# Attention scores as four 64x64 matmuls on the four quadrants of the array, in a hybrid decoder block on 8 cores

## What was changed

The queries are kept dense, in `qT`, with the same layout by head as the keys. A call of `scores(t)` now covers two tiles, t and t + 2, with four matmuls: each takes 64 partitions of queries and keys and writes 64 partitions of output, so each names one quadrant of the array. Tile t sends its first head from rows 0 to 63 to output partitions 0 to 63 and its second from rows 64 to 127 to 64 to 127; tile t + 2 crosses over. Hence the heads of pairs 1 and 3 stand in swapped order, and `values` picks its columns through `head_cols`. There are four score banks instead of two. Four calls (0, 1, 4, 5) take the place of eight, the first waits for all keys, and parts of ga move into the places of the dropped calls. The memset of `q_blk` goes, two copies become one, and a pad (`conv_end`) keeps the tiles behind at or above the conv tiles' end.

```diff
+SCORE_BANKS = (4, 0, 5, 1)
...
-        q_blk = a("q_blk", [P, 2, J, 2, OWN])
+        qT = a("qT", [P, 2, J, OWN])
         ms = a("ms", [P, 2, T])
         prob = a("prob", [P, 4, T])
+        conv_end = a("conv_end", [P, 32])
...
-                        sp.wait_ge(s_mm, KT)
+                        sp.wait_ge(s_mm, KT // 2)
                         sp.wait_ge(max_ready, KT)
...
             act.wait_ge(qT_mm, 1)
-            act.wait_ge(q_zero, 1)
-            for hh in range(2):
-                rows_h = slice(hh * HD, (hh + 1) * HD)
-                copy(q_blk[rows_h, :, :, hh].rearrange("p h j t -> p j h t"),
-                     bank[rows_h, 7].rearrange("p (j h t) -> p j h t", j=J, h=2)).then_inc(q_blk_ready, 1)
+            act.wait_ge(bz_ready, 1)
+            copy(qT[:].rearrange("p h j t -> p j h t"),
+                 bank[:, 7].rearrange("p (j h t) -> p j h t", j=J, h=2)).then_inc(qT_ready, 1)
...
-                dve.wait_ge(s_mm, t + 1)
+                dve.wait_ge(s_mm, t // 4 * 2 + t % 2 + 1)
                 if t >= 2:
                     dve.wait_ge(exp_done, t - 1)
-                own.after(v.tensor_tensor_reduce(ms[:, t % 2], bank[:, 4 + t % 2], mask_sb[:], 1.0, LOW, ALU.add,
+                own.after(v.tensor_tensor_reduce(ms[:, t % 2], bank[:, SCORE_BANKS[t % 4]], mask_sb[:], 1.0, LOW, ALU.add,
...
-            dve.wait_ge(bz_ready, 1)
-            v.memset(q_blk[:], 0.0).then_inc(q_zero, 1)
...
+            def head_rows(hh):
+                return slice(hh * HD, (hh + 1) * HD)
+
             def scores(t):
 
-                pe.wait_ge(k_ready, t + 1)
                 if t == 0:
-                    pe.wait_ge(q_blk_ready, 2)
-                if t >= 2:
+                    pe.wait_ge(k_ready, KT)
+                    pe.wait_ge(qT_ready, 1)
+                if t >= 4:
                     pe.wait_ge(max_ready, t - 1)
-                q = q_blk[:, t // J, t % J].rearrange("p h t -> p (h t)")
-                pe.matmul(bank[:, 4 + t % 2], q, kT[:, t], start=True, stop=True).then_inc(s_mm, 1)
+                for tile, at in ((t, (0, 1)), (t + 2, (1, 0))):
+                    for hh in range(2):
+                        last = pe.matmul(bank[head_rows(at[hh]), SCORE_BANKS[tile % 4]],
+                                         qT[head_rows(hh), tile // J, tile % J], kT[head_rows(hh), tile],
+                                         start=True, stop=True)
+                last.then_inc(s_mm, 1)
...
             scores(0)
             scores(1)
             gate_parts("gc", 3, range(3, 4))
-            scores(2)
-            scores(3)
+            gate_parts("ga", 2, range(0, 1))
             turn_prob(0)
-            gate_parts("ga", 2, range(0, 1))
+            gate_parts("ga", 2, range(1, 2))
             scores(4)
             scores(5)
             turn_prob(1)
-            gate_parts("ga", 2, range(1, 2))
-            scores(6)
-            scores(7)
-            gate_parts("ga", 2, range(2, 3))
+            gate_parts("ga", 2, range(2, 4))
             turn_prob(2)
-            gate_parts("ga", 2, range(3, 4))
             pe.wait_ge(max_ready, KT)
...
+            def head_cols(head):
+
+                at = head ^ (head // 2 % 2)
+                return slice(at * OWN, (at + 1) * OWN)
...
-                        head = half * J + j
                         last = pe.matmul(turned(2)[half * OWN:(half + 1) * OWN, j],
-                                         pxT[:, c, head * OWN:(head + 1) * OWN], w[:, c % 2, half, j],
+                                         pxT[:, c, head_cols(half * J + j)], w[:, c % 2, half, j],
```

More of the change, by code:

```diff
@@ L277, in decoder_block @@
         k_rotated, k_ready = sem("k_rotated"), sem("k_ready")
-        q_ready, qT_mm, q_zero, q_blk_ready = sem("q_ready"), sem("qT_mm"), sem("q_zero"), sem("q_blk_ready")
+        q_ready, qT_mm, qT_ready = sem("q_ready"), sem("qT_mm"), sem("qT_ready")
         s_mm, max_ready, exp_done = sem("scores_mm"), sem("max_ready"), sem("exp_done")
```

## The computation

```python
def block(i):
    qb = lax.dynamic_slice_in_dim(qh, i * Q_BLOCK, Q_BLOCK, axis=3)
    s = jnp.einsum('bhmqd,bhmkd->bhmqk', qb, kh).astype(jnp.float32) * scale
    qpos = i * Q_BLOCK + jnp.arange(Q_BLOCK)
    mask = kpos[None, :] <= qpos[:, None]
    p = jax.nn.softmax(jnp.where(mask, s, NEG_INF), axis=-1)
    a = p[:, :, 0] - lam * p[:, :, 1]
    return jnp.einsum('bhqk,bhkd->bhqd', a.astype(vh.dtype), vh)
```

## Where the time went without the edit

| | |
|---|---|
| time, median of 3 runs | 420.95 us (420.95 to 421.66) |
| profiled execution: span of the slowest core | 411.8 us |
| spans of the 8 cores | 405.0 to 411.8 us |
| what lies around the span (median less span) | 9.1 us |
| TensorE busy / VectorE busy / ScalarE busy | 67% / 47% / 22% of the span |
| DMA | mean 313 GB/s, 128.79 MB |

### Its profile

How to read it: one execution, slowest core, us unless ns; L and a number is a source line. 1 busy time by engine, 2 the same in 40 slices (tenths; PEclk the granted TensorE clock), 3 DMA queues, 4 the chain that set the end, 5 groups by cost and what they waited for, 6 DMA issues and landing times.

```text
span 411.8 us, 3541 instructions; the slowest of 8 cores (405.0 to 411.8 us)
## 1 busy us (share of the span) xinstructions
PE 276.8 (67%) x1272; PEld 129.3 (31%) x1272; DVE 192.9 (47%) x476; ACT 92.6 (22%) x169; POOL 62.4 (15%) x70
## 2 busy tenths in 40 slices
PE   0899989999999999998426353508145543365554
PEld 0685256373336775434213111102011110011110
DVE  1636463734471002025731889487435444434454
ACT  2686533423445122010003011011000000000002
POOL 0000000000000000000720060604333312333200
PEclk9999999999999999999958595956686666666689
DMA  7999999998999999869899589999999999999992
GB/s 163 360 315 331 341 344 338 343 347 251 325 324 348 342 343 343 286 214 295 258 318 344 204 268 326 338 350 343 344 342 337 337 322 329 337 344 341 347 314 111
DMA packets 19602, 128.79 MB, mean 313 GB/s; under 512 B 2304, under 2 KB 2304, under 8 KB 5120
## 3 DMA queue, kind: packets, MB, share of 16 engines
q0 software_dynamic: 9504, 67.11, 48.2%
q1 hardware_dynamic: 9936, 61.44, 45.0%
q10 hardware_dynamic: 144, 0.00, 0.0%
HBM read 128.29 MB, written 0.26 MB: 312 GB/s over the span
## 4 chain that ended last, share of the span: by engine, by line
PE 41%; DMA 34%; DVE 11%; issue 5%; another core or an unknown queue 4%; ACT 3%; POOL 1%; POOLq 0%; DVEq 0%; SPq 0%; ACTq 0%
DMA uv<-in_experts,expert 22%; PE bank L926 10%; DMA ring<-in_weights 6%; PE bank L1187 6%; PE bank L947 5%; PE bank L949 5%; PE bank L948 5%; DMA uv<-in_experts,last_rows 4%; PE bank L1155 3%; DVE junk_d L879 2%; DMA xT_raw<-in_x_turned 2%; PE bank L1087 2%; PE bank L996 2%; PE bank L954 1%
## 5 line engine op out<-in xcount | busy, mean ns | idle before, releaser
L1187 PE MATMUL bank<-uv,spread 128*64 128x512 f32 x256 | 85.0, 823 | 97.8 <-DVE spread L890 97.5
L879 DVE CUSTOM_DVE_ANT_0 junk_d<-uv,bank 128x1024 bf16<-128x1024 f32 x64 | 78.1, 1221 | 74.2 <-DMA uv<-in_experts,expert 71.8
L394 POOL DMA_INDIRECT uv<-in_experts,expert x62 | 58.4, 942 | 320.2 <-DVE expert L821 195.5
L1187 PEld LDWEIGHTS bank<-uv,spread 128*64 128x64 f32 x256 | 22.7, 187 | 159.3 <-DVE spread L890 113.8
L926 PE MATMUL bank<-ring,xT_own 128*64 128x512 f32 x192 | 43.9, 599 | 0.0
L587 ACT ACTIVATE hid<-dots,rs 128x4 f32<-128x4 f32 (+2 forms) x20 | 5.9, 296 | 153.4 <-DVE dots L879 153.4
L947 PE MATMUL bank<-xT_hi,kw_hi 128*128 128x512 f32 x64 | 26.3, 411 | 14.4 <-DVE xT_lo L635 12.0
L949 PE MATMUL bank<-xT_hi,kw_lo 128*128 128x512 f32 x64 | 25.5, 398 | 0.0
L948 PE MATMUL bank<-xT_lo,kw_hi 128*128 128x512 f32 x64 | 25.4, 397 | 0.0
L420 ACT ACTIVATE k_rot<-bank 32x512 f32<-32x512 f32 x32 | 18.8, 588 | 23.0 <-PE bank L949 19.5
L926 PEld LDWEIGHTS bank<-ring,xT_own 128*64 128x64 f32 x192 | 12.6, 136 | 25.8 <-issue 23.8
(11 more groups left out here) (184 smaller groups left out, 302.9 us busy)
## 6 DMA issues: line engine op xcount, KB each, us to landing
ring<-in_weights SPq DMA_DIRECT2D x47, 1024.0 KB, 14.6
late<-in_weights SPq DMA_DIRECT2D x4, 1024.0 KB, 22.5
xT_raw<-in_x_turned SPq DMA_DIRECT2D x4, 512.0 KB, 10.4
x_sb<-in_x_tok SPq DMA_DIRECT2D x4, 512.0 KB, 15.7
ring<-in_weights SPq DMA_DIRECT2D x2, 512.0 KB, 8.4
uv<-in_experts,expert POOLq DMA_INDIRECT x62, 19.4
rope_sb<-in_rope_k SPq DMA_DIRECT2D x1, 512.0 KB, 17.8
rows_sb<-in_rows SPq DMA_DIRECT2D x1, 512.0 KB, 15.7
```

The lines of the kernel that those rows point to most:

```text
L394: pool.indirect_dma_start(out=dst, out_offset=None, in_=table, in_offset=bass.IndirectOffsetOnAxis(ap=rows, axis=0)).then_inc(landed, 16)
L879: v.tensor_tensor_reduce(junk_d[:], uv[:, s % GSLOTS, 0:D], xd, 1.0, 0.0, ALU.mult, ALU.add, accum_out=dots[:, s:s + 1]).then_inc(dot_done, 1)
L1187: last = pe.matmul(bank[half * OWN:(half + 1) * OWN, 1], w, uv[:, s % GSLOTS, D + half * HALF:D + (half + 1) * HALF], start=False, stop=s ...
```

## Timing with the edit

Change in run time: -0.43%.

The changed kernel takes 419.31 us (median of 20 runs) against 420.95 for the kernel before (20 runs of its own). The ratio of the two is 0.9957, with a 95% interval of 0.9942 to 0.9972: a gain of 1.8 us, between 1.2 and 2.4. The forecast was 419.8, a gain of 1.15.

The account below looks back on a forecast made before the run. TensorE was taken to bound attention, with VectorE's chain next: of 3.82 us saved on scores, 1.20 reach the products, the other parts nothing. Span 411.8 - 1.2 = 410.6 us, time 419.8 us, range 418.0 to 422.6.

Parts of the forecast that it names:

- What bounds the kernel: Attention: TensorE is the chain, busy without a break from 105 to 160 us; VectorE is next, with 1.4 us slack.
- rival F: Attention: all 3.8 us saved on TensorE arrive, 417.1 us; it needs VectorE's chain shorter; chance 0.04.
- Scores at 1.91 us for sixteen records: Score matmuls: four quadrants run at once, two calls take 1.91 us, and TensorE is asked for 3.82 us less.
- The end of attention: From scores to products with x: VectorE's chain stays, TensorE idles, products start at 126.35 against 127.55, 1.20 us earlier.
- 2.6: TensorE in attention: of 3.82 us saved, 2.6 us turn into idle time.
- Copies, memset, waits, loads: Around attention: one query copy for two, no memset, new waits and loads in time; all worth nothing.
- Placement: Tiles and banks: moving the values' column blocks and the banks changes no instruction's size; no term in the sum.
- Downstream: From products to first gather: TensorE is the chain, so gathers start 1.2 us earlier and the rest moves with them.
- Rival E: Attention: idle times of 1.5 and 0.5 us bring TensorE to 1.2 GHz, costing some 2.9 us, 422.6 us; chance 0.04.
- Rival B: Scores: quadrants run only two at a time, products start 1.55 us later than before, 422.5 us; chance 0.14.
- C: After 197 us: core 1's remote stall grows by the gain, or gathers are commonly paced; no change, 421.0 us; chance 0.09.
- D: After 197 us: core 1's remote stall goes and core 7 becomes the slowest, 418.1 us; chance 0.09.

Follow-up runs that it names:

- e4: Kernel before, with the product of the first map with its factor left out of VectorE's differences; products 22.63 us behind the first score record on all 8 cores.
- e5: Changed kernel, with the product of the first map with its factor left out of the differences; products 19.77 us behind the first score record on core 0.
- e8_pipelined2: Changed kernel with VectorE's order pipelined to avoid waiting for exponentials, and one gate part moved ahead of the third transposes; ratio to before 0.9901.
- e2: Changed kernel with the second tile of a call not crossed, so both tiles use the two diagonal quadrants; ratio to before 1.0017.
- e10_after: Changed kernel without an edit, run again in the rounds of the other experiments; ratio to before 0.9958.
- e1_pad: Changed kernel with the pad conv_end grown from 32 to 512 columns, putting the tiles behind attention back in their old place; ratio to before 0.9963.
- e9_one_gap: Changed kernel with the first conv part waiting for five row maxima in place of eight, making two idle times one; ratio to before 0.9967.

## Review

### Why the prediction was right or wrong, point by point

**What bounds the kernel** was right, and e4 and e5 show it as a pair: TensorE before, VectorE's chain 1.3 us behind it. But "almost without a break" passes over the four waits of 0.88 us for ScalarE. "Nothing shortens it", in rival F, was true of this change; e8_pipelined2 shows that the order of instructions alone does.

**Scores at 1.91 us for sixteen records** held: 1.88. The rows at which the bound was taken, four column groups at once and two row groups at once, composed. The Trainium skill's rule (TensorEngine Tiling (Array Packing), Restrictions and Gotchas), that different row tiles cannot access one PSUM bank simultaneously, did not slow this: here two row groups wrote one bank at the same time on different partitions, and sixteen records took 1.88 us, where pairs one after the other took 3.58 (e2). The measurement decides for this case. What two row groups do on the same partitions of a bank was not tried.

**The end of attention** was forecast 1.20 us earlier and came 1.28 earlier; idle times of 1.5 and 0.5 us were forecast and 1.59 and 0.49 found, with the releasers named, and a third of 0.18. The "2.6" that were to turn into idle time do not follow from 1.5 and 0.5; 2.26 were found. The small rest is a misread wait. The 0.78 us from the end of a difference to the projection behind its transposes were taken where TensorE still had scores 2 and 3 to finish when the difference ended (110.62 against 110.28). Where it stands ready, the same distance is 0.64 us (121.55 to 122.19). The chain of before, core 1, at that place:

```profile
108.71 1.91 PE bank L996 x4
```

**Copies, memset, waits, loads** cost nothing, as forecast: the one query copy takes 0.60 us and ends 1.2 us ahead of the scores, row maxima wait for scores once, and no products wait for a load.

**Placement** is the step that failed. The pad was read as harmless ("moving the values' column blocks, and the banks, changes no instruction's size"), while the tiles behind it moved by 1920 bytes a partition, and that is worth 0.38 us, about a fifth of the measured gain. No row of before shows such a thing, so the sum could not have had its size; but the layout did move, and a bound for it was missing.

**Downstream** was right otherwise: the gathers moved by attention's 1.28 and the placement's 0.38, and the time followed, 1.8 us (1.2 to 2.4) for 1.66.

**The size** was therefore forecast at two thirds: 1.15 for 1.8 us. The mechanism was right and a term of 0.38 us stood at nothing.

**Rival E** had a chance of 0.04 and a price of 2.9 us. The mechanism is real on 2 of 8 cores in two of the profiles; the price was taken from a stretch behind 12 us of idle time, where the rows named give 2.09 (5.72 less 3.63) and not 2.9, and is 1.05 us here. "With 2.0 us idle between 160 and 184 it stayed at 1.00" was a poor argument against it, as that idle time is cut into four pieces, the longest 0.60 us. What it costs in the time of the slowest core is not shown: in the profile of e10_after that is core 2, and not one of the two that fell, and how many cores fell in the other executions is not on record.

**Rival B** had the right sign and mechanism, 1.18 us in place of 1.55. **C and D**: the stall neither went nor grew. In each of the 13 profiles ScalarE waits 8.9 to 15.8 us on remote, on three or four cores of one die and on none of the other: die 0 in eight profiles (cores 0 to 3), die 1 in five, the changed kernel's first among them. The longest wait of a profile is 15.2 to 15.8 us, also where the gathers start 3.6 us earlier. From the first gather to the end it is 208 to 218 us whatever the kernel, core by core, which is too wide to show 1.7 us; what the profile calls remote stays open.

### What to carry to other kernels

When an engine's work is cut, first sum the next engine's chain in the same stretch: here 3.8 us spared gave 1.3, and 2.0 more came only when the order on VectorE and ScalarE was changed as well. Look in that chain for the waits on a third engine: here they were what could be taken out. The idle time that is left over is not free on TensorE: fill it where you can, since at 1.2 GHz the work behind it can take back what was gained. And a change of a tile's size moves every tile behind it, so pad to the old place before crediting the change with the difference.

### What the runs showed of the hardware that had not been expected

Four 64x64 fp32 matmuls of 512 columns, on four quadrants, run in the time of one: 16 records in 1.88 us, against 3.58 on two quadrants and 3.63 for 8 records of full matmuls. The forecast had taken this as a bound; no row of before had it. The fp32r products with x depend on the place of their tiles: a step of twelve with the values between takes 4.01 or 3.97 us, switched by 128 bytes a partition, on all 8 cores; the key products of the same shape do not. A single idle time of 1.59 us was followed by 1.2 GHz on 4 of 16 cores of two profiles (e1_pad and e10_after) and not on the others, with the same instructions in front of it; one of 2.15 us on 3 of 8 cores (e9_one_gap); idle times of 1.14 us and less on none of 40.
